# Order of the last weight loads in a mixture-of-experts trunk

## What was changed

The down weights of expert q are loaded behind its own up weights from expert 22 on, and not behind the up weights of expert q+1. The gate weights become the last loads, behind the down weights of expert 31. The projection weights are loaded once, in front of the down weights of expert 21, into `b_rest`, a tile free by then; the four projection products run inside the up matmuls of expert 31, one behind each load's matmuls, through one bank and a ScalarE copy to the tile `ple_proj`. Expert 31 no longer gathers for an expert that isn't there. ScalarE and VectorE split the gate weights later, and sigmoids, products and squares of the five last tiles are interleaved. The semaphore `w_used` is divided: `up_used` and `down_used` count the uses by the experts. The diff, cut:

```diff
-FINAL_BANK = [4, 5, 1, 2, 4]
-PROJ_BANK = [3, 0, 6, 7]
+FINAL_BANK = [4, 5, 6, 7, 1]
+PROJ = [(0, 0), (0, 1), (1, 0), (1, 1)]
+EARLY_LOADS = 22
...
             def refill_up(q, j, e):
 
                 for c in range(UP_UNITS):
-                    sp.wait_ge(w_used, used_before(q - 2) + c + 1)
+                    sp.wait_ge(up_used, UP_UNITS * (q - 2) + c + 1)
                     load_up(j, c, e)
 
             def refill_down(q, e):
 
                 for c in range(DOWN_UNITS):
-                    sp.wait_ge(w_used, used_before(q - 1) + UP_UNITS + c + 1)
+                    sp.wait_ge(down_used, DOWN_UNITS * (q - 1) + c + 1)
                     load_down(c, e)
 
-
-
-            with sp.Fori(1, N_EXP // 2) as i:
-                for j in range(2):
-                    refill_up(2 * i + j, j, 2 * i + j)
-                    refill_down(2 * i + j - 1, 2 * i + j - 1)
-            sp.wait_ge(flag_ready, 1)
-            overflow = sp.value_load(flag[0:1, 0:1], min_val=0, max_val=1)
-            q = N_EXP - 1
-
-            def load_ple():
-
-                sp.dma_start(up_ring[:, 4, :].rearrange("p (c n) -> p c n", c=2),
-                             ple_proj_w[0].rearrange("(c p) n -> p c n", p=P)).then_inc(ple_proj_loaded, 16)
+            def load_gate():
+
                 for m in range(4):
                     sp.dma_start(up_ring[:, m, :].rearrange("p (c n) -> p c n", c=2),
                                  ple_gate_w[0, m * 256:(m + 1) * 256, :].rearrange("(c p) n -> p c n", p=P)
                                  ).then_inc(ple_gate_loaded[m], 16)
 
+            with sp.Fori(1, EARLY_LOADS // 2) as i:
+                for j in range(2):
+                    refill_up(2 * i + j, j, 2 * i + j)
+                    refill_down(2 * i + j - 1, 2 * i + j - 1)
+            sp.wait_ge(b_parts_ready, 1)
+            sp.dma_start(b_rest[:, :].rearrange("p (c n) -> p c n", c=2),
+                         ple_proj_w[0].rearrange("(c p) n -> p c n", p=P)).then_inc(ple_proj_loaded, 16)
+            refill_down(EARLY_LOADS - 1, EARLY_LOADS - 1)
+            with sp.Fori(EARLY_LOADS // 2, N_EXP // 2) as i:
+                for j in range(2):
+                    refill_up(2 * i + j, j, 2 * i + j)
+                    refill_down(2 * i + j, 2 * i + j)
+            sp.wait_ge(flag_ready, 1)
+            overflow = sp.value_load(flag[0:1, 0:1], min_val=0, max_val=1)
             with sp.If(overflow < 1):
-                sp.wait_ge(w_used, used_before(N_EXP - 2) + UP_UNITS)
-                load_ple()
-                refill_down(q, q)
+                load_gate()
             with sp.If(overflow > 0):
-                refill_down(q, q)
                 with sp.Fori(1, ROUNDS) as r:
                     with sp.Fori(0, N_EXP // 2) as i:
                         for j in range(2):
                             q = N_EXP * r + 2 * i + j
                             refill_up(q, j, 2 * i + j)
                             refill_down(q, 2 * i + j)
-                sp.wait_ge(w_used, used_before(ROUNDS * N_EXP))
-                load_ple()
+                sp.wait_ge(up_used, UP_UNITS * ROUNDS * N_EXP)
+                load_gate()
...
+            def gate_sigmoid(i):
+
+                a, at, n = FINAL[i]
                 act.wait_ge(ple_gate_done, i + 1)
                 nc.scalar.activation(ple_sig[:, a, at:at + n], ps[:, FINAL_BANK[i], at % 512:at % 512 + n],
                                      ACT.Sigmoid, scale=rstd[:, a:a + 1]).then_inc(ple_sig_ready, 1)
-            nc.scalar.activation(small[:, 34:35], eps, ACT.Sqrt)
-            for i, (a, at, n) in enumerate(FINAL):
+
+            def tile_squares(i):
+
+                a, at, n = FINAL[i]
                 act.wait_ge(ple_x_ready, i + 1)
                 own(nc.scalar.activation(xs[:, a, at:at + n], x_sb[:, a, at:at + n], ACT.Square,
                                          accum_out=part_ssq[:, i:i + 1]))
-                last = at + n == D
                 before_it = eps if at == 0 else mean_sq[:, i - 1 - a:i - a]
-                out_it = rms[:, a:a + 1] if last else mean_sq[:, i - a:i - a + 1]
-                ins = nc.scalar.activation(out_it, part_ssq[:, i:i + 1], ACT.Sqrt if last else ACT.Identity,
-                                           bias=before_it, scale=1.0 / D)
-                if last:
-                    ins.then_inc(final_rms, 1)
+                if at + n == D:
+                    nc.scalar.activation(rms[:, a:a + 1], part_ssq[:, i:i + 1], ACT.Sqrt, bias=before_it,
+                                         scale=1.0 / D).then_inc(final_rms, 1)
                 else:
-                    own(ins)
+                    own(nc.scalar.activation(mean_sq[:, i - a:i - a + 1], part_ssq[:, i:i + 1], ACT.Identity,
+                                             bias=before_it, scale=1.0 / D))
+
+            gate_sigmoid(0)
+            gate_sigmoid(1)
+            tile_squares(0)
+            tile_squares(1)
+            nc.scalar.activation(small[:, 34:35], eps, ACT.Sigmoid)
+            gate_sigmoid(2)
+            tile_squares(2)
+            gate_sigmoid(3)
+            tile_squares(3)
+            gate_sigmoid(4)
+            nc.scalar.activation(small[:, 34:35], eps, ACT.Sqrt)
+            tile_squares(4)
...
             scale_low(3, 0, ROW["ple_norm"], h_hi)
             low_parts(3, 0, ROW["ple_norm"])
-            split_gate(3)
+            for m in range(2):
+                split_gate(m)
             dve.wait_ge(rms_ready, 2)
             nc.vector.reciprocal(rstd, rms).then_inc(rstd_ready, 1)
-
-            dve.wait_ge(ple_proj_done, 1)
-            for i, (a, at, n) in enumerate(FINAL):
+            for m in range(2, 4):
+                split_gate(m)
+
+            def gated_x(i):
+
+                a, at, n = FINAL[i]
                 cols = slice(at, at + n)
                 dve.wait_ge(ple_sig_ready, i + 1)
-                own(nc.vector.tensor_tensor(ple_sig[:, a, cols], ple_sig[:, a, cols],
-                                            ps[:, PROJ_BANK[2 * a + at // 512], at % 512:at % 512 + n], ALU.mult))
+                own(nc.vector.tensor_tensor(ple_sig[:, a, cols], ple_sig[:, a, cols], ple_proj[:, a, cols], ALU.mult))
                 nc.vector.tensor_tensor(x_sb[:, a, cols], x_sb[:, a, cols], ple_sig[:, a, cols],
                                         ALU.add).then_inc(ple_x_ready, 1)
 
-            dve.wait_ge(gain_loaded, 16)
-            for a in range(TT):
+            def final_norm_of(a):
+
                 dve.wait_ge(final_rms, a + 1)
                 own(nc.vector.reciprocal(frstd[:, a:a + 1], rms[:, a:a + 1]))
                 for h in range(2):
@@ -1295,6 +1327,16 @@
                     nc.vector.scalar_tensor_tensor(out=final_out[:, a, cols], in0=x_sb[:, a, cols],
                                                    scalar=frstd[:, a:a + 1], in1=final_gain[:, cols],
                                                    op0=ALU.mult, op1=ALU.mult).then_inc(final_ready, 1)
+
+            dve.wait_ge(ple_proj_ready, len(PROJ))
+            gated_x(0)
+            gated_x(1)
+            dve.wait_ge(gain_loaded, 16)
+            gated_x(2)
+            final_norm_of(0)
+            gated_x(3)
+            gated_x(4)
+            final_norm_of(1)
...
+            def up(q, j, turn, first=False, with_projection=False):
...
-                    last.then_inc(w_used, 1)
+                    last.then_inc(up_used, 1)
+                    if with_projection:
+                        ple_projection(c)
...
+            def ple_projection(i):
+
+                a, h = PROJ[i]
+                if i == 0:
+                    pe.wait_ge(ple_proj_loaded, 16)
+                else:
+                    pe.wait_ge(ple_proj_ready, i)
+                wp = b_rest[:, :].rearrange("p (c n) -> p c n", c=2)
                 for k in range(PLE // P):
-                    last = nc.tensor.matmul(ps[:, PROJ_BANK[2 * a + h], :], pT[:, k, a * P:(a + 1) * P],
+                    last = nc.tensor.matmul(ps[:, GATHER, :], pT[:, k, a * P:(a + 1) * P],
                                             wp[:, k, h * 512:(h + 1) * 512], start=(k == 0), stop=(k == PLE // P - 1))
-                if done:
-                    last.then_inc(ple_proj_done, 1)
+                last.then_inc(ple_proj_done, 1)
+
+            def expert(q, j, turn, first=False, last=False):
+
+                up(q, j, turn, first=first, with_projection=last)
+                if first:
+                    pe.wait_ge(gates_ready, 1)
+                    for a in range(TT):
+                        ins = nc.tensor.transpose(ps[0:N_EXP, WT, a * P:(a + 1) * P], gate_w[:, a, 0:N_EXP],
+                                                  ident[:, :])
+                    ins.then_inc(gateT_done, 1)
+                if not last:
+                    gather(q + 1, 1 - j)
+                if first:
+                    pe.wait_ge(gateT_ready, 1)
+                    pe.wait_ge(bdown_loaded, 32)
```

(123 more changed lines are left out.)

56 lines of the change are left out of this document (29 added, 27 removed).

## The computation

```python
def run_block(args):              # one expert e, its rows
    xb = hf[tok_b]
    gu = xb @ w_up[e] + b_up[e]                   # 1024 x 2048
    x_glu, x_lin = jnp.split(gu, 2, axis=-1)
    x_glu = jnp.minimum(x_glu, SWIGLU_LIMIT)
    x_lin = jnp.clip(x_lin, -SWIGLU_LIMIT, SWIGLU_LIMIT)
    act = x_glu * jax.nn.sigmoid(SWIGLU_ALPHA * x_glu) * (x_lin + 1.0)
    y = act @ w_down[e] + b_down[e]               # 1024 x 1024
    return y * gate_b[:, None]
...
h = rms_norm(x, ple_norm[i])
x = x + jax.nn.sigmoid(h @ ple_gate_w[i]) * (p[i] @ ple_proj_w[i])
return rms_norm(x, final_norm)
```

## The kernel as it stood

| | before |
| --- | --- |
| median of 3 runs | 1192.65 us |
| the profiled execution | 1192.3 us span |
| TensorE busy | 1120.9 us, 94% |
| VectorE busy | 442.2 us, 37% |
| ScalarE busy | 237.5 us, 20% |
| DMA, mean over the span | 375 GB/s, 447.50 MB |
| chain that ended last, by engine | DMA 49%, PE 41%, DVE 6% |

### Its profile

How to read it: one execution, slowest core, us unless ns; L and a number is a source line. 1 busy time by engine, 2 the same in 40 slices (tenths; PEclk the granted TensorE clock), 3 DMA queues, 4 the chain that set the end, 5 groups by cost and what they waited for, 6 DMA issues and landing times.

```text
span 1192.3 us, 14656 instructions
## 1 busy us (share of the span) xinstructions
PE 1120.9 (94%) x5843; PEld 527.9 (44%) x5843; DVE 442.2 (37%) x721; ACT 237.5 (20%) x317; POOL 10.5 (1%) x29
## 2 busy tenths in 40 slices
PE   8999999899999999999999999999999999999996
PEld 8999998433333333333333333333333333333345
DVE  5899895722322322222222222222222222222272
ACT  5455453211111111111111111111111111111152
POOL 2000000000000000000000000000000000000000
PEclk9999999999999999999999999999999999999998
DMA  9864569899999999999999999999999999999910
GB/s 301 300 211 150 189 248 325 345 416 429 426 427 430 428 429 428 429 428 428 429 428 429 428 429 428 430 428 429 427 429 429 428 429 428 429 428 429 421 77 35
DMA packets 58406, 447.50 MB, mean 375 GB/s; under 512 B 4115, under 2 KB 26891, under 8 KB 33707
## 3 DMA queue, kind: packets, MB, share of 16 engines
q1 hardware_dynamic: 57236, 443.65, 89.9%
q0 software_dynamic: 672, 1.99, 0.6%
q10 hardware_dynamic: 471, 1.47, 0.3%
HBM read 446.05 MB, written 1.05 MB: 375 GB/s over the span
## 4 chain that ended last, share of the span: by engine, by line
DMA 49%; PE 41%; DVE 6%; issue 2%; ACT 2%; POOL 1%; SPq 0%; DVEq 0%; POOLq 0%; ACTq 0%
DMA down_ring<-in_expert_w_down_dram 48%; PE ps L1625 14%; PE ps L1574 11%; PE ps L1397 5%; PE ps L1407 3%; PE ps L1692 2%; PE ps L1481 1%; DVE w_lo L420 1%; DMA up_ring<-in_w_in_dram 1%; PE ps L1639 1%; DVE work L1226 1%; PE ps L1393 1%; PE ps L1647 1%; PE ps L1489 1%; PE ps L1615 0%
## 5 line engine op out<-in xcount | busy, mean ns | idle before, releaser
L1574 PE MATMUL ps<-up_ring,hT 128*64 128x512 f32 x2048 | 446.6, 594 | 0.9 <-DVE hT L1172 0.9
L1625 PE MATMUL ps<-down_ring,hT 128*64 128x512 f32 x1024 | 248.2, 629 | 44.8 <-DMA down_ring<-in_expert_w_down_dram 41.7
L1574 PEld LDWEIGHTS ps<-up_ring,hT 128*64 128x64 f32 x2048 | 147.3, 137 | 294.3 <-issue 293.2
L1218 DVE TENSOR_SCALAR work<-ps 128x512 f32<-128x512 f32 x32 | 22.1, 692 | 490.5 <-PE ps L1585 490.5
L1625 PEld LDWEIGHTS ps<-down_ring,hT 128*64 128x64 f32 x1024 | 71.5, 143 | 197.9 <-issue 138.1
L1240 DVE TENSOR_TENSOR x_sb<-x_sb,ps 128x1024 f32<-128x1024 f32 x65 | 78.9, 1214 | 185.2 <-PE ps L1639 179.7
L773 ACT ACTIVATE work<-work 128x512 f32<-128x512 f32 x32 | 20.2, 630 | 444.0 <-DVE work L1218 444.0
L640 ACT ACTIVATE w_hi<-up_ring 128x2048 fp32r<-128x2048 f32 x31 | 59.2, 1914 | 79.7 <-PE ps L1407 47.9
L1397 PE MATMUL ps<-h_hi,w_hi 128*128 128x256 f32 x304 | 74.2, 284 | 0.0
L1397 PE MATMUL ps<-h_lo,w_hi 128*128 128x256 f32 x304 | 73.7, 283 | 0.0
L420 DVE TENSOR_TENSOR w_lo<-up_ring,w_hi 128x2048 fp32r<-128x2048 f32 x32 | 72.9, 2284 | 2.0 <-ACT w_hi L640 1.0
(11 more groups left out here) (248 smaller groups left out, 823.9 us busy)
## 6 DMA issues: line engine op xcount, KB each, us to landing
up_ring<-in_expert_w_up_dram SPq DMA_DIRECT2D x128, 2048.0 KB, 27.0
down_ring<-in_expert_w_down_dram SPq DMA_DIRECT2D x64, 2048.0 KB, 24.0
up_ring<-in_w_in_dram SPq DMA_DIRECT2D x21, 1024.0 KB, 5.8
up_ring<-in_branch_w_dram SPq DMA_DIRECT2D x6, 1024.0 KB, 4.9
up_ring<-in_w_out_dram SPq DMA_DIRECT2D x4, 1024.0 KB, 6.6
up_ring<-in_ple_gate_w_dram SPq DMA_DIRECT2D x4, 1024.0 KB, 18.2
x_sb<-in_x_dram SPq DMA_DIRECT2D x2, 512.0 KB, 3.8
up_ring<-in_w_in_dram SPq DMA_DIRECT2D x2, 512.0 KB, 6.8
```

Of the source, the lines that this page charges most:

```text
L1574: last = nc.tensor.matmul(ps[64 * g:64 * g + 64, GLU + part, :], xe[:, j, k % 4, k // 4, :], w[:, D * part + 512 * g:D * part + 512 * (g + ...
L1625: last = nc.tensor.matmul(ps[64 * g:64 * g + 64, Y, :], actT[:, r, c, :], down_units[:, c, D * r + 512 * g:D * r + 512 * (g + 1)], start=( ...
```

## Forecast, written ahead of the run

The prediction took the weight stream to limit the expert loop, 29.3 us per expert against TensorE's 27.2. Expert 31's down matmuls ending at 1141 us plus a tail of about 42 gave 1183 us, 8 times in 10 between 1178 and 1189.

## Measured

The edit hardly moved the run time (-0.21%).

The changed kernel takes 1189.97 us, the median of 14 runs (1187.05 to 1193.56), against 1192.95 us of the kernel before (14 runs, 1190.72 to 1194.45). The ratio is 0.9979, with the 95% interval 0.9969 to 0.9989: 0.2% faster, and outside the range that was given, above it.

The account below looks back on a forecast made before the run.

Parts of the forecast that it names:

- the sum: Whole kernel: expert 31's down matmuls end at 1141 us, a tail of about 42 us follows, giving 1183 us.
- TensorE needs 27.2 us an expert, the loads 29.3, so it catches up: Expert loop, from expert 22 on: TensorE can catch up about 2.1 us per expert over the last ten.
- The queue never runs dry at the change of order: Loads from expert 20's down weights on: back to back from 822.9 us, expert 30's last up piece landing at +266.3.
- the rival by which every down load would stall the queue: Down loads wait for buffers, queue empty 1.5 us in each of ten experts: about 1198 us; slower was given 0.06.
- The four products cost 6.9 us in expert 31 and end the down matmuls at 1141: Expert 31: 13.7 us of up matmuls plus 6.9 of products; down matmuls end at 1140.1, say 1141, instead of 1147.0.
- A dip of the clock costs 1 us: End of expert 31's down matmuls: 1140.1 us, put at 1141 for a clock dip, with 0.97 granted.
- The tail becomes 42 us: After expert 31's down matmuls: 45.3 us falls to about 42 as the projections, 6.9 us, leave.
- the scaling of the rows: Tail: about 1.7 of the projections' 6.9 us was covering the scaling of the transposed rows.
- the new ending is no shorter: After the last gate matmul: two more table loads at 1.28 us; ScalarE's chain ends about 1.5 us later than before.

## Looking back

### Why the prediction was wrong

The prediction was 1183 us, within 1178 to 1189, for a kernel that takes 1190. The direction was right, the gain was a third of that forecast: 3.0 us, not 9.7. In the traces, read from the last point that the change leaves alone, the first down products of expert 20, it is 3.8 us where the sum had 9.3. Of the 5.5 us that are missing there, 4.3 went before the end of expert 31's down matmuls and 1.2 behind it.

**The main cause.** The load order brings a gain: alone in the old kernel it ended the down matmuls of expert 31 8.7 us earlier. The rest of the change gave most of that back. The four projection products were moved from behind the experts into the up matmuls of expert 31, where TensorE was for the most part itself the limit: these took 22 us, and 16.1 without the products. With the products left out the kernel took 0.9939 of the time before, with them 0.9979, 4.8 us more. The forecast had counted on this, with 6.9 us for the products. What it had at 1 us, and what failed most, was TensorE's clock. Where the products had stood, and where the gather for a next expert had stood, TensorE now waits for other engines, and in some executions its clock then falls to half. With transposes as fillers in both waits the kernel took 0.9948, 3.7 us less than the changed kernel. In the trace of the changed kernel one more fall of the clock, in expert 20, also held up the loads at the change of order.

Point by point:

- *TensorE needs 27.2 us an expert, the loads 29.3, so it catches up.* Right: in the stretch from 830 to 950 us it was 98% busy, and the down matmuls of successive experts began 27.2 us apart, 843.29 and 870.45. From 995 us on it waited for up weights, by 0.5 and 1.2 us in each expert.
- *The queue never runs dry at the change of order.* Missed, 2.1 us. The forecast reckoned all loads one right behind the other, with the projection load in the place where they wait for expert 20's buffer. The windows of the changed kernel show a gap:

```profile
818.00:820.00 2.00, 2.00 (x10) 0.57 (x8) 0.00 (x0) 0.00 (x0) 0.00 (x0) 0.97 0.93 375
820.00:822.00 2.00, 2.00 (x10) 0.50 (x10) 1.11 (x1) 0.38 (x1) 0.00 (x0) 1.00 0.91 211
822.00:824.00 2.00, 2.00 (x12) 0.72 (x10) 1.06 (x6) 0.00 (x0) 0.00 (x0) 1.00 0.88 369
```

  In the 30 us around it the bandwidth was 399 and not 429 GB/s, 7% of 30 us. The buffer came free late because of the clock. The next two rows are the changed kernel's first eight down products of expert 20 and the issue of the down loads of expert 21, which waits for them; behind them stand the same two of the kernel that has one filler more in expert 31, and is the same up to there:

```profile
814.43 5.35 PE L1657 MATMUL ps<-down_ring,hT 128*64 128x512 f32 x16 [2.19 <-DMA down_ring<-in_expert_w_down_dram]
...
819.83 4.97 SPq L477 DMA_DIRECT2D down_ring<-in_expert_w_down_dram  x2
```

```profile
815.97 3.65 PE L1657 MATMUL ps<-down_ring,hT 128*64 128x512 f32 x16 [1.21 <-DMA down_ring<-in_expert_w_down_dram]
...
819.67 5.31 SPq L477 DMA_DIRECT2D down_ring<-in_expert_w_down_dram  x2
```

  The slow products, at a granted clock of 0.54 from 814.43 to 818 us, moved the issue from 3.7 to 5.4 us behind their start. All seven traces with the new order fall into these two kinds: three with 5.26 to 5.35 us and 362 to 399 GB/s between 800 and 830 us (the changed kernel, the load order alone, the kernel without the products), four with 3.65 us and 418 to 423 GB/s, which is 0.4 to 0.8 us lost. So about 1.5 of the 2.1 us are the clock's; why the other two slow traces lost more than the changed kernel's isn't shown. This happens once and not for each expert, so the rival by which every down load would stall the queue did not come about.
- *The four products cost 6.9 us in expert 31 and end the down matmuls at 1141.* The cost was seen and mis-sized: the products take 1.92 us each, 7.7, and not 1.72; with them the up part took 21.8 us where the sum had 20.6.
- *A dip of the clock costs 1 us.* This is the step that failed most. The forecast took the dips of the weight-bound loop as its measure, where they cost nothing, and did not see that dropping the gather and moving the products open new waits on the path, nor that a dip ahead of the changed loads would delay one. The timeline shows 1.82 and 0.69 us of idle time ahead of the down products of expert 31, and these windows the clock:

```profile
1130.00:1132.00 2.00, 0.66 (x4) 0.42 (x4) 1.82 (x2) 0.48 (x1) 0.00 (x0) 1.00 1.03 410
1132.00:1134.00 2.00, 1.83 (x6) 0.60 (x8) 0.00 (x0) 0.12 (x1) 0.00 (x0) 0.54 1.02 408
```

  The granted clock is 0.54 of full speed, which is nearly all of the time the lower of its two levels, 1.2 and 2.4 GHz, and the first eight down products take 5.33 us in place of 3.65. With the same two waits ahead of it, the same work took 3.65 us in three other traces (without the products, with the old ending, with TensorE's branches exchanged), so the fall does not come in every execution. The Trainium skill, "TensorE: Matmul & The Clock Gate", section "HAM oscillation — how this bites in real kernels", describes a wait of TensorE after which its next work runs at the halved clock. By that rule, this case's trace agrees with its 5.33 us, and the 3.65 of the other traces show that these waits do it only in some executions. In the profiled execution the second wait, 3.4 us ahead of the gate matmuls, did no harm; but of four variants of the changed kernel without a filler at this place three had slow gate products there, 5.50, 6.63 and 5.50 us in place of 3.9, and one had not (3.91). In the trace the clock thus took about 1.5 us at the change of order and 1.7 here, where the forecast had 1. In the times the fillers, which act on the last two waits alone, gained 3.7 us. By the count of the traces (one fall in four ahead of the down products, for 1.7 us; three in five ahead of the gate products, for 1.6, 1.6 and 2.7) about 1.6 us would be expected, an estimate; the intervals, 0.9930 to 0.9966 and 0.9969 to 0.9989, allow that too. Single runs with the fillers still lie 5.6 us apart, and 6.5 without, so the spread has other causes as well.
- *The tail becomes 42 us.* It is 43.2. Unseen was a pause of 1.66 us between the ready operand and the first gate matmul, of which no wait of the program tells. With TensorE's two branches exchanged it was gone there and 2.96 us long at the place to which the jump over the other branch had moved. It is the fetching of code: the first matmul behind the pause starts 1.5 to 1.75 us after the end of a transfer of instructions, which moved with the jump. So of the 6.9 us of products taken out of the tail only half was won: from the last down product to the first gate product it takes 8.7 us, with 3.4 us of products in between before the change and without them after it. The forecast had half of this, the scaling of the rows. By these stretches the move cost more than it won, 5.9 us in expert 31 against 3.4 in the tail, an estimate. Seen rightly was that the new ending is no shorter: after the last gate matmul it takes 12.1 us, before 10.8, and with the old order put back 10.8 again. ScalarE loads its table two times more, 1.28 us each.

What stays open: how often the clock falls at each of the three places, since each trace is one execution, and what decides it; and whether the change would do better with the products left in the tail, which no run here tried.

### What to carry to other kernels

Work moved off the tail is won only if the place that receives it has room: ask of the new place which engine sets the time there at that moment, after the other half of the change has acted. Here the loads of expert 31 came early enough for TensorE to be the limit there for the most part, and of the products' 7.7 us 5.9 went onto its path. And before filler work is taken from between two waits, look what it covered: an operand's scaling, the clock, a pause at a jump. A dip of the clock that is free in a loop bound by its loads is free only as long as no load waits for the work that it slows.

### What the runs showed of the hardware

The Trainium skill, "Advanced Engine Details and Errata", section "ISA Cache", states that code is held in few, large lines of 16 KB, 256 instructions each; the transfers of 16,384 bytes in these traces agree.
- The same program up to expert 20 reached the same instruction between 814.43 and 820.06 us in eight traces. Differences of spans of two single traces below 5 us say little here unless both are read from a common point.
